# Eight-core hybrid decoder block: the conv gate's projection with tokens as stationary side, between the halves of the keys, and idle products ahead of the transposes

## The chip, the cores and the metric

The kernel runs on one Trainium2 chip, on all 8 cores, as one program without communication between the cores. The metric is the device time in microseconds of the slowest core. Before the change three runs gave 335.97 to 337.13 us, with a median of 336.91.

## The reference

One layer of a decoder block on 512 tokens of width 1024, in float32:

```python
h = rms_norm(x, g_mix)
q, k, v, g_ret, u_val, u_gate, gate_a, gate_b = split(h @ w_in)
A = (silu(g_ret) * group_norm(retention(rot(q), rot(k), v))) @ w_ret_proj
c = u_val * sigmoid(u_gate)                     # 512 channels
B = silu(layer_norm(causal_depthwise_conv31(c))) @ w_conv_proj + b
x = x + (sigmoid(gate_a) * A + sigmoid(gate_b) * B) @ w_out
x = x + peer_ffn(rms_norm(x, g_ffn))            # 8 heads, top 16 of 128 x 128 experts each
return rms_norm(x, g_final)
```

For the change only the line with `u_val * sigmoid(u_gate)` and its place among the other projections of `h` matter. The expert layer gathers, for each token and head, 16 rows of two tables of 16384 x 1024.

## The kernel before, in words

**Split.** Each core owns 64 tokens and reads a window of 512 tokens that ends with its own: keys and values need all 512, the convolution the last 96, everything else the last 64. All matrix products are float32. Each float32 product stands in the trace as two records, a transpose as one.

**Stages.** The window is loaded as four tiles of 128 tokens (`xr`). TensorE transposes each tile in two halves of four (`window`, L452), VectorE copies them to `xT` with the norm's weights (L898). The tile with the own tokens comes first, then the query's product (`Q`), the spreading of the reciprocal norms (`RB`), the conv value `UV`, the other three tiles, the two rotary tables (`CS`, L484), the conv gate `UG`, the two halves of the keys (`K`, L494), the gates `GR` and `GA` (L426), the scores (`SC`, L509), the product of scores and tokens (`G`, L520), the output of the retention (`RO`, L545), then `GB`, the projections `PA` and `PB`, `WO`, the queries `QT0` to `QT3` of the expert layer, and the ranking of the experts. From the first ranks on, POOL gathers expert rows (8 KB each, 128 rows at a time, 64 tiles, 8 slots, L858), VectorE takes their dot products (L1191) and TensorE adds them up (L650).

**Order.** Every engine has its instructions in an order written by hand. TensorE counts the finished jobs in one semaphore, so `JOBS` (L99 to L106) has to list them in the order of its program: `done(engine, job)` waits for that count. The eight banks of PSUM are handed out in a ring along this list.

**Queues.** The weights are loaded by SyncE's queue in blocks of 1 MB (`LOADS`, L83) into ten slots of 8 KB per partition, and four extra ones (`LOAD_SLOT`, L128). A block whose slot was used before waits, in the queue's order, until the job that read the old block is done (L354), and everything behind it waits too. The own tile of x goes through ScalarE's queue. Issued before any wait are the two halves of Q's block with the parameters between them, `UV`'s two blocks, the rope tables, three tiles of x, the constants, and the blocks of index 3 to 9. `UG` has the indices 3 and 4, `K` has 5.

**The convolution.** `UV` and `UG` give channels on partitions: the weights are the stationary side, 128 x 128 at a time, and the 96 tokens of `xT` are the moving side (`columns`, L399), 32 products each. VectorE multiplies both by the reciprocal norms (`conv_in`, L929), ScalarE takes the sigmoid of the gate (L725), VectorE multiplies them into `cpad` (L947). Then come 31 rounds of 4 taps (L953, L956; 128 x 64 each). VectorE's order is: rounds 0 to 2, the rotation and masking of the queries (L964 to L972), rounds 3 to 19, the four scaled score tiles `scm` (L985) that `G` waits for, rounds 20 to 30. The channel mean `CM` of the taps stands on TensorE between `G` and `RO` (L534), and `CV` of the squares after the first part of `GB`.

**POOL** rotates the keys: for each half, as soon as ScalarE has copied it out of PSUM (L727), two products with the rotary tables (L841), then two combinations (L843, L844).

**Idle products.** `warm(n)` (L462) issues `n` products of 128 x 256 on zeros into a bank that nobody reads then: `WARM[0]` = 5 of them ahead of the own tile's transposes, `WARM[1]` = 5 between these and `Q`.

```python
        pe.wait_ge(warm_in, 1)
        warm(WARM[0])
        pe.wait_ge(ident_done, 2)
        window(WT - 1)
        warm(WARM[1])
        pe.wait_ge(xT_done, 2)
        columns("Q", 1, xT[:, :, SEQ - T:], T)
```

## Time and profile before

| | us |
|---|---|
| median of three runs | 336.91 (335.97 to 337.13) |
| the profiled execution, its own time | 335.94 |
| span of its slowest core, core 4 | 334.1 |
| spans of its eight cores | 331.5 to 334.1 |
| TensorE busy on core 4 | 266.0 (80% of the span) |
| VectorE busy | 183.0 (55%) |
| ScalarE busy | 56.2 (17%) |
| POOL busy | 75.1 (22%) |
| DMA | 106.89 MB, mean 320 GB/s |

The profile is of one execution, and of its slowest core where no other is named. Times count from the first instruction of the span. "PE" is TensorE's products, "DVE" VectorE, "ACT" ScalarE, "SP" SyncE. The device time is somewhat longer than the span. The chain of waits is followed back from the last instruction: at each step to what released it. Of the span, 43% of this chain lies on TensorE and 41% on DMA, the latter nearly all in the gathers of the expert rows.

### The profile page before, as it was taken

The page shows a single profiled execution, that of the slowest core. Times are in us where ns is not written, and L with a number is a line of the kernel's source. Part 1 is how long each engine was busy: PE and PEld are TensorE (multiplying, and loading weights), DVE is VectorE, ACT ScalarE, POOL GpSimd, SP SyncE. Part 2 cuts the span into 40 slices and gives each one's busy share as a digit, 9 for nine tenths or more (in the row PEclk, how much of TensorE's full clock was granted, in tenths as well). Part 3 has the DMA queues.
Part 4 walks back from the last instruction along what each step waited for, and adds up shares of the span by engine and source line. Part 5 has one row for each costly group of instructions (what it writes and reads, how often), then busy time and mean ns, then how long its engine had stood idle before and what let it go on. Part 6 is the DMA issues. An engine that isn't in the chain of part 4 may idle for free.

```text
span 334.1 us, 4589 instructions; the slowest of 8 cores (331.5 to 334.1 us)
## 1 busy us (share of the span) xinstructions
PE 266.0 (80%) x1598; PEld 126.4 (38%) x1598; DVE 183.0 (55%) x694; ACT 56.2 (17%) x113; POOL 75.1 (22%) x98
## 2 busy tenths in 40 slices
PE   5999999999999889579686786586666685667774
PEld 3898644688345545123241231212211211212110
DVE  0225499991411486787549854796543443443452
ACT  1442004024500341320022000120000000000003
POOL 2000036000030054223222253232332323224100
PEclk9999999999999989877998797877976979778776
DMA  7999999999999989999999999999999999999991
GB/s 157 313 337 332 331 340 341 331 343 339 321 341 337 334 282 292 334 324 340 334 332 346 321 336 344 332 335 334 333 322 347 333 340 329 330 343 339 339 307 46
DMA packets 15922, 106.89 MB, mean 320 GB/s; under 512 B 1782, under 2 KB 2294, under 8 KB 3612
## 3 DMA queue, kind: packets, MB, share of 16 engines
q0 software_dynamic: 9504, 67.11, 59.8%
q1 hardware_dynamic: 6108, 38.83, 35.1%
q10 hardware_dynamic: 288, 0.66, 0.7%
q8 instruction: 13, 0.21, 0.2%
q14 instruction: 9, 0.07, 0.1%
HBM read 106.33 MB, written 0.26 MB: 319 GB/s over the span
## 4 chain that ended last, share of the span: by engine, by line
PE 43%; DMA 41%; DVE 8%; issue 3%; POOL 2%; ACT 1%; POOLq 0%; DVEq 0%; ACTq 0%
DMA rows<-table,idx 34%; PE psum L426 10%; PE psum L650 6%; PE psum L414 5%; DMA rows<-table,last_idx 5%; DVE rows L1191 4%; PE psum L520 4%; PE psum L494 4%; PE psum L441 3%; PE psum L641 3%; DMA xr<-xw 2%; POOL rows L858 2%; PE psum L458 1%; PE psum L545 1%; PE psum L509 1%
## 5 line engine op out<-in xcount | busy, mean ns | idle before, releaser
L1191 DVE SCALAR_TENSOR_TENSOR rows<-rows,psum 128x1024 f32<-128x1024 f32 x64 | 78.1, 1221 | 64.0 <-DMA rows<-table,idx 58.0
L641 PE MATMUL psum<-hsplit,sel 64*128 64x512 f32 x256 | 53.4, 505 | 51.3 <-DVEq L886 51.2
L858 POOL DMA_INDIRECT rows<-table,idx x62 | 58.6, 945 | 148.7 <-PE psum L650 117.2
L650 PE MATMUL psum<-rows,wide_w 128*32 128x512 f32 x512 | 83.0, 776 | 3.2 <-DMA rows<-table,last_idx 2.0
L641 PEld LDWEIGHTS psum<-hsplit,sel 64*128 64x128 f32 x256 | 22.6, 216 | 97.0 <-DVEq L886 89.7
L800 ACT ACTIVATE ge<-dots 128x2 f32<-128x2 f32 (+1 forms) x34 | 6.9, 203 | 160.5 <-DVE rows L1191 160.4
L650 PEld LDWEIGHTS psum<-rows,wide_w 128*32 128x32 f32 x512 | 15.8, 130 | 46.9 <-issue 33.9
L956 DVE SCALAR_TENSOR_TENSOR cacc<-cpad,prm,cacc 128x64 f32<-128x64 f32 x120 | 30.2, 329 | 0.1
L414 PEld LDWEIGHTS psum<-xT,wslot 128*128 128x128 f32 x160 | 18.2, 192 | 0.8 <-issue 0.8
L414 PE MATMUL psum<-xT,wslot 128*128 128x96 f32 (+1 forms) x160 | 18.4, 275 | 0.0
L426 PE MATMUL psum<-wslot,hT 128*64 128x512 f32 (+1 forms) x96 | 18.0, 524 | 0.0
L426 PE MATMUL psum<-wslot,hnT 128*64 128x256 f32 x128 | 15.9, 401 | 0.1
L841 POOL TENSOR_TENSOR ktmp<-kraw,cs 128x512 f32<-128x512 f32 x4 | 5.2, 1319 | 46.4 <-ACT kraw L700 46.4
L1204 DVE TENSOR_TENSOR wide_w<-ge,gm 128x16 f32<-128x16 f32 (+1 forms) x34 | 6.4, 187 | 15.9 <-ACT ge L800 15.9
L520 PE MATMUL psum<-scm,xr 128*128 128x256 f32 x64 | 14.0, 379 | 0.0
L494 PE MATMUL psum<-xT,wslot 128*128 128x512 f32 x32 | 13.9, 593 | 0.0
L520 PEld LDWEIGHTS psum<-scm,xr 128*128 128x128 f32 x64 | 12.2, 190 | 1.6
L426 PEld LDWEIGHTS psum<-wslot,hnT 128*64 128x64 f32 x128 | 9.2, 145 | 7.4 <-issue 3.4
L851 POOL CAST sel<-pair 128x64 fp32r<-128x64 f32 x16 | 2.9, 235 | 36.6 <-issue 36.6
L898 DVE TENSOR_TENSOR xT<-psum,prm 128x512 f32<-128x512 f32 x8 | 5.5, 691 | 9.8 <-PE psum L458 8.8
L1136 DVE SCALAR_TENSOR_TENSOR picked<-cst,pf,cande 128x54 bf16<-128x54 f32 (+1 forms) x56 | 10.8, 256 | 0.0
L426 PEld LDWEIGHTS psum<-wslot,hT 128*64 128x64 f32 x96 | 6.7, 137 | 9.2 <-issue 8.1
(186 smaller groups left out, 227.7 us busy)
## 6 DMA issues: line engine op xcount, KB each, us to landing
wslot<-weights SPq DMA_DIRECT2D x33, 1024.0 KB, 19.3
xr<-xw SPq DMA_DIRECT2D x3, 512.0 KB, 15.9
wslot<-weights SPq DMA_DIRECT2D x2, 512.0 KB, 8.5
keyT<-keys SPq DMA_DIRECT2D x1, 1024.0 KB, 10.4
rows<-table,idx POOLq DMA_INDIRECT x62, 18.3
xr<-xw ACTq DMA_DIRECT2D x1, 512.0 KB, 8.0
cst<-consts SPq DMA_DIRECT2D x1, 173.0 KB, 15.2
thin_rope<-rope SPq DMA_DIRECT2D x1, 144.0 KB, 14.4
```

The source lines that it names most:

```text
L414: mm = pe.matmul(b[:, t * n:(t + 1) * n], w[:, c, :], rhs[:, c, :], start=(c == 0), stop=(c == DC - 1))
L426: mm = pe.matmul(b[half * T:(half + 1) * T, 0:n], lhs(c), w[:, q, half * n:(half + 1) * n], start=(c == 0), stop=(c == chunks - 1))
L441: mm = pe.matmul(b[half * T:(half + 1) * T, 0:2 * P], lhs(c), w[:, half * HD + piece * 2 * P:half * HD + (piece + 1) * 2 * P], start=(fres ...
L494: mm = pe.matmul(b, w[:, c, :], xT[:, c, :], start=(c == 0), stop=(c == DC - 1))
L520: mm = pe.matmul(b[:, j * H * T:(j + 1) * H * T], xr[:, mt, c * P:(c + 1) * P], scm[:, mt, :], start=(mt == 0), stop=(mt == WT - 1))
L641: mm = pe.matmul(psum[:, BANK["BC", g][half], :], sel[tok, g % NT, :], hsplit[tok, part, :], start=(part == 0), stop=(part == 1))
L650: mm = pe.matmul(psum[q * 32:(q + 1) * 32, ACC, :], wide_w[:, g % Z_SLOTS, th, NT - 1 - n:NT - 1 - n + T // 2], rows[:, slot, 1, half * HD ...
L800: act.activation(ge[:, batch.start:batch.stop], dots[:, batch.start:batch.stop], ACT.Gelu).then_inc(gelu_done, 1)
L858: pool.indirect_dma_start(rows[:, g % G_SLOTS, :, :].rearrange("p a d -> p (a d)"), None, table, bass.IndirectOffsetOnAxis(idx[:, g // SNT ...
L956: ins = dve.scalar_tensor_tensor(cacc[:, ch, :], src, PR("dww", ch * TAPS + k), cacc[:, ch, :], ALU.mult, ALU.add)
L1136: n_k = step(dve.scalar_tensor_tensor(picked[:, k, 0:n], C("iota")[:, 0:n], pf[:, s, k:k + 1], cande[:, s, 0:n], ALU.is_equal, ALU.mult, a ...
L1191: dve.scalar_tensor_tensor(u, u, 1.0, psum[:, b:b + 2, :].rearrange("p b d -> p (b d)"), ALU.mult, ALU.mult, accum_out=dots[:, g:g + 1]).t ...
```

## The change

The gate's projection is turned round: the tokens of the last tile (128 columns of `xT`) are the stationary side and the weights, stored in chunks of 512 columns, the moving side, 8 products of 128 x 512. Its result has tokens on partitions. ScalarE takes the sigmoid right from PSUM, with the reciprocal norm of each token as its scale, into `sg`, which moves to another place in SBUF. TensorE then transposes `sg` in four pieces (`GT`), and VectorE multiplies the value by them, read from PSUM, into `cpad`. The order on TensorE becomes: half 0 of the keys, the gate, three chunks of half 1 of the keys, `GT`, the other five chunks. The loads and their slots follow: the keys' block is loaded first. The mean `CM` moves behind `RO`. The idle products are 14 ahead of the transposes and 2 behind them. The load of the parameters goes ahead of that of Q's first half.

```diff
--- before.py
+++ after.py
@@ -80,7 +80,7 @@
 ROWP_AT, N_ROWP = offsets(ROWP)
 
 
-LOADS = [("Q", 0), ("UV", 0), ("UV", 1), ("UG", 0), ("UG", 1), ("K", 1)]
+LOADS = [("Q", 0), ("UV", 0), ("UV", 1), ("K", 1), ("UG", 0), ("UG", 1)]
 LOADS += [(job, part) for job, n in [("GR", 2), ("GA", 4)] for part in range(n)] + [("RO", 0), ("RO", 0)]
 LOADS += [(job, part) for job, n in [("GB", 4), ("PA", 2)] for part in range(n)] + 2 * [("PB", 1)] + 4 * [("WO", 1)]
 LOADS += [(f"QT{s}", part) for s in range(STAGES) for part in range(2)]
@@ -91,14 +91,15 @@
 LATE_SLOTS = 8
 G_SLOTS = 8
 Z_SLOTS = 8
-WARM = (5, 5)
+GATE_AT = 3
+WARM = (14, 2)
 SINGLES = 4
 BATCHES = [range(g, g + 2) for g in range(0, TILES - SINGLES, 2)] + [range(g, g + 1) for g in range(TILES - SINGLES, TILES)]
 
 
 JOBS = [("XT", 2 * WT - 2), ("XT", 2 * WT - 1), ("Q", 0), ("RB", 0), ("UV", 0), ("UV", 1)]
-JOBS += [("XT", i) for i in range(2 * WT - 2)] + [("CS", 0), ("CS", 1)] + [("UG", 0), ("UG", 1), ("K", 0), ("K", 1), ("GR", 0), ("GR", 1)]
-JOBS += [("GA", i) for i in range(4)] + [("SC", 0), ("SC", 1)] + [("G", i) for i in range(4)] + [("CM", 0), ("RO", 0)]
+JOBS += [("XT", i) for i in range(2 * WT - 2)] + [("CS", 0), ("CS", 1)] + [("K", 0), ("UG", 0), ("UG", 1), ("GT", 0), ("K", 1), ("GR", 0), ("GR", 1)]
+JOBS += [("GA", i) for i in range(4)] + [("SC", 0), ("SC", 1)] + [("G", i) for i in range(4)] + [("RO", 0), ("CM", 0)]
 JOBS += [("GB", 0), ("CV", 0), ("GB", 1), ("GB", 2), ("YT", 0), ("GB", 3)]
 JOBS += [("PA", 0), ("PA", 1), ("PB", 0), ("PB", 1), ("MT", 0), ("MT", 1), ("WO", 0), ("WO", 1)]
 JOBS += [("HT", 0), ("HT", 1), ("QT0", 0), ("QT0", 1), ("FX", 0), ("FX", 1), ("FS", 0), ("FS", 1), ("MS", 0)]
@@ -125,7 +126,7 @@
 
 SLOT_KB = [64 + 8 * w for w in range(W_SLOTS)] + [16, 24, 32, 0]
 SLOT_OPEN = {10: ("GR", 0), 11: ("GR", 0), 12: ("SC", 1), 13: ("G", 3)}
-LOAD_SLOT = [0, 1, 2, 3, 4, 5, 6, 7, 8, 9, 0, 1, 2, 3, 4, 5, 10, 11, 8, 9, 0, 1, 6, 7, 12, 13, 2, 3, 4, 5, 0, 1, 6, 7]
+LOAD_SLOT = [0, 1, 2, 3, 4, 5, 6, 7, 8, 9, 0, 1, 2, 4, 5, 3, 10, 11, 8, 9, 0, 1, 6, 7, 12, 13, 2, 3, 4, 5, 0, 1, 6, 7]
 LOAD_AFTER, LOAD_NTH = [], []
 for _i, _w in enumerate(LOAD_SLOT):
     _same = [i for i in range(_i) if LOAD_SLOT[i] == _w]
@@ -194,6 +195,7 @@
     scm = at("scm", [P, WT, H * T], 48)
     hs = at("hs", [P, DC, H * T], 52)
     cs = at("cs", [P, 2, SEQ], 60)
+    sg = at("sg", [P, CH * P], 56)
 
     wslot = [at(f"wslot{w}", [P, 2 * DC * P], kb) for w, kb in enumerate(SLOT_KB)]
     at_kb = 64 + 8 * LATE_SLOTS
@@ -226,7 +228,6 @@
     picked = at("picked", [P, TOPK, NCAND], top[0], BF16)
     equal = at("equal", [P, RANKS, CAND_8], top[0])
     val = more("val", [P, CH, CW])
-    sg = more("sg", [P, CH, CW])
     cpad = more("cpad", [P, CH, CW])
     qraw = more("qraw", [P, 2, T])
     qrot = more("qrot", [P, 2, T])
@@ -318,7 +319,7 @@
     qrow_done, qT_done, sc_done, exp_done, gelu_done = (sem(n) for n in ("qrow_done", "qT_done", "sc_done", "exp_done", "gelu_done"))
     sqf_done, rtf_done, fin_act = sem("sqf_done"), sem("rtf_done"), sem("fin_act")
 
-    warm_in, ones_in, qraw_done, val_done, ug_done = (sem(n) for n in ("warm_in", "ones_in", "qraw_done", "val_done", "ug_done"))
+    warm_in, ones_in, qraw_done, val_done, cpad_done = (sem(n) for n in ("warm_in", "ones_in", "qraw_done", "val_done", "cpad_done"))
     xT_done, r2_done, diag_done, rb_done, hT_done, qz_done, conv_done, scm_done = (sem(n) for n in ("xT_done", "r2_done", "diag_done", "rb_done", "hT_done", "qz_done", "conv_done", "scm_done"))
     cc_done, cvar_done, gvar_done, cn_done, yrow_done, mix_done = (sem(n) for n in ("cc_done", "cvar_done", "gvar_done", "cn_done", "yrow_done", "mix_done"))
     x1_done, hnT_done, rst1_done, hn_done, lo_done, exp_in, spread_done = (sem(n) for n in ("x1_done", "hnT_done", "rst1_done", "hn_done", "lo_done", "exp_in", "spread_done"))
@@ -357,8 +358,8 @@
         def load_x(tt):
             sp.dma_start(xr[:, tt, :], xw[tt * P:(tt + 1) * P, :]).then_inc(x_in[tt], 16)
 
+        sp.dma_start(prm[:, :], params).then_inc(prm_in, 16)
         sp.dma_start(wslot[0][:, 0:D], weights[0][:, 0:D]).then_inc(q_left_in, 16)
-        sp.dma_start(prm[:, :], params).then_inc(prm_in, 16)
         sp.dma_start(wslot[0][:, D:], weights[0][:, D:2 * D]).then_inc(w_in[0], 16)
         load(1)
         load(2)
@@ -482,17 +483,33 @@
         for w in range(2):
             b = start(("CS", w))
             end(pe.matmul(b, thin_rope[:, 2 * SEQ:], thin_rope[:, w * SEQ:(w + 1) * SEQ], start=True, stop=True))
-        columns("UG", 2, xT[:, :, SEQ - CW:], CW)
-
-        load = FIRST_LOAD["K"]
-        weights_in(load)
+        def key_half(j, chunks):
+            w = w_slot(FIRST_LOAD["K"], 2)[:, j, :].rearrange("p (c m) -> p c m", c=DC)
+            for c in chunks:
+                mm = pe.matmul(bank(("K", j)), w[:, c, :], xT[:, c, :], start=(c == 0), stop=(c == DC - 1))
+            return mm
+
+        weights_in(FIRST_LOAD["K"])
         pe.wait_ge(xT_done, 2 * WT)
-        for j in range(2):
-            b = start(("K", j))
-            w = w_slot(load, 2)[:, j, :].rearrange("p (c m) -> p c m", c=DC)
-            for c in range(DC):
-                mm = pe.matmul(b, w[:, c, :], xT[:, c, :], start=(c == 0), stop=(c == DC - 1))
+        start(("K", 0))
+        end(key_half(0, range(DC)))
+
+        b = start(("UG", 0))
+        for part in range(2):
+            load = FIRST_LOAD["UG"] + part
+            weights_in(load)
+            w = w_slot(load, HC)
+            for q in range(HC):
+                c = part * HC + q
+                mm = pe.matmul(b, xT[:, c, SEQ - P:], w[:, q, :], start=(c == 0), stop=(c == DC - 1))
             end(mm)
+
+        start(("K", 1))
+        key_half(1, range(GATE_AT))
+        pe.wait_ge(sg_done, 1)
+        transposes(("GT", 0), sg)
+        end(key_half(1, range(GATE_AT, DC)))
+
         def own(c):
             return hT[:, c, T:]
 
@@ -528,10 +545,6 @@
         def channel_sum(job, src):
             b = start((job, 0))
             end(pe.matmul(b[:, 0:2 * P], mean512[:, :], wide(src[:, :, :]), start=True, stop=True))
-
-        pe.wait_ge(pair_done, 3)
-        pe.wait_ge(conv_done, TAPS * CH)
-        channel_sum("CM", cacc)
 
         b = start(("RO", 0))
         pe.wait_ge(hs_done, DC)
@@ -546,6 +559,9 @@
                                    start=(c == 0), stop=(c == DC - 1))
         end(mm)
 
+        pe.wait_ge(pair_done, 3)
+        pe.wait_ge(conv_done, TAPS * CH)
+        channel_sum("CM", cacc)
         project_part("GB", own, DC, 4, HD, 0)
         pe.wait_ge(csq_done, 1)
         channel_sum("CV", csq)
@@ -721,11 +737,13 @@
         for w in range(2):
             copy_out(("CS", w), cs[:, w, :]).then_inc(cs_done, 1)
             free(("CS", w), cs_done, w + 1)
-        act.wait_ge(ug_done, 1)
-        act.activation(wide(sg[:, :, :]), wide(sg[:, :, :]), ACT.Sigmoid).then_inc(sg_done, 1)
         for j in range(2):
             copy_out(("K", j), kraw[:, j, :]).then_inc(kraw_done, 1)
             free(("K", j), kraw_done, j + 1)
+            if j == 0:
+                done(act, ("UG", 1))
+                act.activation(sg[:, :], bank(("UG", 0)), ACT.Sigmoid, scale=rst3).then_inc(sg_done, 1)
+                free(("UG", 0), sg_done)
         copy_out(("GR", 1), wide(gs[:, :, :]), ACT.Silu, n=2 * P).then_inc(gs_done, 1)
         free(("GR", 0), gs_done)
         copy_out(("GA", 3), sa[:, :], ACT.Sigmoid).then_inc(sa_done, 1)
@@ -924,15 +942,11 @@
         for part in range(2):
             dve.tensor_tensor(hT[:, 4 * part:4 * part + 4, :], xT[:, 4 * part:4 * part + 4, SEQ - P:], bc(rrow[:, :], 1, 4), ALU.mult).then_inc(hT_done, 1)
 
-        def conv_in(job, dst, signal):
-            done(dve, (job, 1))
-            dve.tensor_tensor(dst[:, :, :], bank((job, 0))[:, 0:CH * CW].rearrange("p (c n) -> p c n", c=CH), bc(rrow[:, P - CW:], 1, CH), ALU.mult).then_inc(signal, 1)
-            free((job, 0), signal, 1)
-
-        conv_in("UV", val, val_done)
+        done(dve, ("UV", 1))
+        dve.tensor_tensor(val[:, :, :], bank(("UV", 0))[:, 0:CH * CW].rearrange("p (c n) -> p c n", c=CH), bc(rrow[:, P - CW:], 1, CH), ALU.mult).then_inc(val_done, 1)
+        free(("UV", 0), val_done, 1)
         for tt in range(WT - 1):
             window(tt)
-        conv_in("UG", sg, ug_done)
         dve.wait_ge(sq_done, WT)
         inverse_square(slice(0, WT - 1))
 
@@ -943,8 +957,9 @@
         dve.tensor_tensor(cmask[:, :, :], bc(rd[:, WT - 1, :], 2, T), bc(C("causal"), 1, H), ALU.mult).then_inc(cmask_done, 1)
 
         dve.wait_ge(val_done, 1)
-        dve.wait_ge(sg_done, 1)
-        after(dve.tensor_tensor(wide(cpad[:, :, :]), wide(val[:, :, :]), wide(sg[:, :, :]), ALU.mult))
+        done(dve, ("GT", 0))
+        dve.tensor_tensor(cpad[:, :, :], val[:, :, :], bank(("GT", 0)).rearrange("p (c n) -> p c n", c=CH)[:, :, P - CW:], ALU.mult).then_inc(cpad_done, 1)
+        free(("GT", 0), cpad_done, 1)
 
         def tap(k):
             for ch in range(CH):
@@ -1307,7 +1322,7 @@
 
     w_in = a["w_in"][0]
     q, k, v, g_ret, u_val, u_gate, gate_a, gate_b = np.split(w_in, [256, 512, 1024, 1536, 2048, 2560, 3584], axis=1)
-    every = [pairs(halves(q)), pairs(u_val), pairs(u_gate), pairs(halves(k)), chunks(g_ret, 4), chunks(gate_a, 2), chunks(v, 4), chunks(gate_b, 2),
+    every = [pairs(halves(q)), pairs(u_val), pairs(halves(k)), chunks(u_gate, 4), chunks(g_ret, 4), chunks(gate_a, 2), chunks(v, 4), chunks(gate_b, 2),
              chunks(a["w_ret_proj"][0], 2), chunks(a["w_conv_proj"][0], 2), chunks(turns(a["w_out"][0]), 2)]
     every += [chunks(turns(w), 4) for w in np.split(a["w_query"][0], STAGES, axis=1)]
     params = [cols(a["rms_mix_g"][0]), cols(turns(a["rms_ffn_g"][0])), cols(a["conv_ln_g"][0]), cols(a["conv_ln_b"][0]),
```

## Rows read from the trace of the kernel before

**Rows 1.** The list of cores: span and mean granted TensorE clock.

```profile
core 4: 334.1 us, clock 0.888
...
core 7: 331.5 us, clock 0.906
```

**Rows 2.** The page, part 2: DMA share in tenths and GB/s, 40 slices.

```profile
DMA  7999999999999989999999999999999999999991
GB/s 157 313 337 332 331 340 341 331 343 339 321 341 337 334 282 292 334 324 340 334 332 346 321 336 344 332 335 334 333 322 347 333 340 329 330 343 339 339 307 46
```

**Rows 3.** Windows on core 4: busy us by engine, clock, DMA share, GB/s.

```profile
120.00:122.00 2.00, 1.10 (x4) 0.22 (x3) 1.82 (x15) 0.98 (x2) 1.52 (x2) 1.00 0.84 320
122.00:124.00 2.00, 1.99 (x10) 0.73 (x10) 1.86 (x17) 1.13 (x2) 1.49 (x2) 0.72 0.53 139
122.00:128.00 6.00, 5.99 (x32) 3.00 (x34) 5.72 (x40) 2.49 (x4) 4.66 (x5) 0.72 0.86 264
```

**Rows 4.** The chain of waits of core 4: start us, us, what.

```profile
14.48 3.52 PE psum L414 x32
...
25.39 2.62 PE psum L458 x24
...
29.92 7.32 PE psum L414 x64
37.24 13.76 PE psum L494 x32
51.00 10.47 PE psum L426 x64
61.47 3.65 PE psum L509 x16
65.12 13.81 PE psum L520 x64
78.94 0.43 PE psum L530 x2
79.37 0.54 issue
...
83.62 1.72 PE psum L426 x8
...
120.18 1.13 POOL rows L858
```

**Rows 5.** Core 7 in time order, TensorE and POOL: start us, us, engine, line.

```profile
26.72 7.38 PE L414 MATMUL psum<-xT,wslot 128*128 128x96 f32 x64
...
117.04 1.13 POOL L858 DMA_INDIRECT rows<-table,idx  x1 [23.64 <-DVE idx L1156]
```

**Rows 6.** VectorE of core 4 in time order, and one row of ScalarE.

```profile
26.14 4.88 DVE L898 TENSOR_TENSOR xT<-psum,prm 128x512 f32<-128x512 f32 x6
...
39.02 0.55 DVE L947 TENSOR_TENSOR cpad<-val,sg 128x384 f32<-128x384 f32 x1
...
44.14 19.84 DVE L956 SCALAR_TENSOR_TENSOR cacc<-cpad,prm,cacc 128x64 f32<-128x64 f32 x68
63.89 0.75 DVE L985 TENSOR_TENSOR scm<-psum,rd 128x256 f32<-128x256 f32 x2
...
66.06 8.71 DVE L956 SCALAR_TENSOR_TENSOR cacc<-cpad,prm,cacc 128x64 f32<-128x64 f32 x44
...
80.44 0.42 ACT L740 ACTIVATE csq<-cc 128x256 f32<-128x256 f32 x1 [0.62 <-DVE cc L995]
```

**Rows 7.** TensorE of core 4 in time order, the first two groups.

```profile
1.25 4.64 PE L464 MATMUL psum<-hs 128*128 128x256 f32 x10 [1.25 <-DVE hs L888]
8.94 1.94 PE L458 MATMUL psum<-cst,xr 128*128 128x128 f32 x8 [3.05 <-DMA xr<-xw]
```

**Rows 8.** VectorE's taps in 51.75 to 57, and POOL's last rotation step.

```profile
L956 DVE SCALAR_TENSOR_TENSOR cacc<-cpad,prm,cacc 128x64 f32<-128x64 f32 x5 | 5.4, 1149 | 0.0
...
55.71 1.32 POOL L844 TENSOR_TENSOR krot<-ktmp 128x512 f32<-128x512 f32 x1
```

## The prediction

> **What bounds the kernel now.** I read the list of cores first: core 4 is the slowest at 334.1 us, core 7 the fastest at 331.5 [rows 1]. The profiled execution took 335.94 us, 1.84 more than core 4's span, and the median of the runs is 336.91. My sum is made on core 4, against 335.94, and the difference is then put on the median. What this kernel can show against no change is 0.3%, about 1.0 us.
>
> Then the slices of the page: the DMA engines are full from the second slice to the last but one [rows 2]. Windows around the start of the expert gathers show the only hole: a share of 0.84 in 120 to 122 us and 0.53 in 122 to 124 [rows 3]. The weights have run out there and the rows have not begun to flow. So there are two stages. Up to the first gather, issued by POOL at 120.18 [rows 4], the end is set by a chain on TensorE; after it by bytes. On core 4 the second stage takes 334.1 - 120.18 = 213.9 us from the first issue, and with the DMA empty at its start a later first issue moves the end one for one. An earlier one gains only until the hole is closed. Core 7 tells how much is hidden while weights are still in the queue: its first gather is 3.14 us earlier [rows 5] and its end 2.6 [rows 1], so 0.5 of 3.1.
>
> The chain of waits shows the first stage: TensorE without a break from 14.48 to 78.94, by Q, the convolution's value, transposes, rope, gate, keys, GR and GA, scores (SC) and G [rows 4]. VectorE is read in time order beside it. It makes the convolution's input (cpad) at 39.02, and the scaled scores (scm) that G reads stand behind twenty of the 31 tap rounds in its stream: they begin at 63.89, and SC ends at 65.12 [rows 4, 6]. The slack of VectorE is thus 1.2 us.
>
> **The idle products.** The 5 products at 1.25 took 4.64 us, 0.93 each; the first transposes at 8.94 took 1.94 for 8, after 3.05 us of idleness, where 24 later ones take 2.62 [rows 4, 7]. That is half rate (1.2 instead of 2.4 GHz) and full rate; a 256-column product at full rate is 13.81/32 = 0.43 us, G's. Nine more products in front: from 5.9 us they end at 5.9 + 9 x 0.43 = 9.8 at full rate, at 13.7 if half rate lasted. I take 9.7, since the part that was slow in the other bursts was 3 to 5 us. X was there at 8.94, so the transposes start 0.8 late, take 0.9 instead of 1.94, and end at 10.6. VectorE's copies go at 4.88/6 = 0.81 each [rows 6]: two of them from the first half's end at 10.2 reach 11.9; two products (0.9) end before. Q starts at 11.9 instead of 14.48: **-2.6**, from +1.8 (half rate up to Q) to -2.8. The parameters' DMA goes ahead of Q's first half, which is issued 0.4 us later; it has two more microseconds before it is read than that, so nothing.
>
> **To the first half of the keys.** Q, RB and value take 25.39 - 14.48 = 10.91, to 22.8; transposes and rope 4.53, to 27.3 [rows 4]. Before, the gate stood here and read the own tokens only. The keys read all of xT, whose copies took 5.63 from the end of the value product (25.39) to 31.02 [rows 4, 6]: 28.5 now. TensorE waits **1.2** there. The keys' block has the queue place of the gate's first one, which core 7 used at 26.72, right behind the rope's products [rows 5]; so nothing more, though up to 1.4 if it lands only at core 4's 29.92.
>
> **Keys and gate.** A product of 512 columns is 13.76/16 = 0.86 us. Keys half 0: 8, to 35.4. Gate: 8 x 0.86 = 6.9 instead of 32 in 7.32 (**-0.4**), to 42.3. Three chunks of half 1 (2.6) to 44.9; ScalarE's sigmoid over 512 columns, under 0.9 if its square of 256 took 0.42 [rows 6], is hidden by them. Four transposes at 2.62/24 = 0.11 (**+0.4**), to 45.3; five chunks to 49.6 [rows 4]. GR, GA 10.47, to 60.1; SC 3.65, to **63.8**, 1.4 earlier than before. POOL rotates each half when it is copied out: the second moves with the keys' end (51.0 to 49.6), the first is 8.7 us earlier (keys half 0 ended at 44.1). Two of the later weight blocks now wait in SP's queue for the gate's blocks, to 38.8 and 42.3, instead of 33.5 and 37.2, with every block behind them. What hides it is the backlog: the DMA is full in all those slices [rows 2], and the 16 MB issued before them (13 blocks of 1.05 MB, x and the constants) last to about 50 us at 0.33 MB per us [rows 2].
>
> **VectorE.** cpad starts at 45.4 instead of 39.02, 6.4 later. From there to the end of the 68 taps before scm it took 63.98 - 39.02 = 24.96. POOL's rotations slow it: in the 5.25 us of the second one, which ended at 57.03, the taps took 1.15 each, 5 of them, where 44 take 8.71 undisturbed, 0.198 each [rows 6, 8]. So 68 taps would be 13.5 and were 19.84: 6.4 lost. The second rotation's share is 5.3 - 5 x 0.198 = 4.4 and stays; the other 2.0 are the first one's, which now falls into VectorE's idle time. That makes 24.96 - 2.0 = 22.9, to 68.3, and the first scm 0.4 later: **G starts at 68.7 instead of 65.12, +3.6**, and TensorE stands idle for 4.9 us. The price of the gate's new place is here. With none of the loss by POOL it would be -0.8, with all of the old one +5.6. The Trainium skill ("SBUF — State Buffer", the two physically separate sides) has the pair of ports that VectorE and GpSimd share as an exclusive lock, whose loser fully blocks. The row shows nearly that; by the page alone all 5.3 would be lost, and the sum would be 0.9 us higher.
>
> **After it.** G restarts after 4.9 us of idleness. At 8.94 an idleness of 3.05 was followed by half rate [rows 7]; at 122, after a stretch with PE busy for 1.10 of 2, the clock stood at 0.72 over six us [rows 3], a loss of 1.7 us. I take **+1.7**, bounds 0 and 2.4 (the 4.8 us of the beginning at half rate). Then the conv's mean (CM, 0.43), which covered part of a wait of 0.97 for ScalarE's last G copy (0.43 and 0.54 of issue), goes behind RO: **+0.4** [rows 4]. The taps' last 44 end near 79, before G, so CM never waits; CM's product csq came 1.5 us after it (80.86 - 79.37) and GB's first part takes 1.72, so CV does not wait either [rows 4, 6]. All the rest to the gathers shifts whole. Weights for QT1 to QT3 and the keys of the experts are issued as much later, and are still ahead of their use.
>
> **Sum**: 3.6 + 1.7 + 0.4 = **+5.7** (the -2.6, +1.2, -0.4 and +0.4 are inside the 1.4 by which SC ends earlier, and all of that is swallowed). First gather at 125.9, core 4's span 339.8, the execution 341.6, on the median **342.6**. The other cores lose more, as the products level their starts, but have no more weights in the queue then, so they only catch up with core 4.
>
> **Rivals.** *The clock holds* (0.20): G goes on at full rate. For it: the 0.54 at 79.37 did no harm. Against: 4.9 is longer than any idleness in this stage. +4.0: 340.9; with 0.5 hidden by weights in the queue and some sizes better, 339.3.
> *The clock falls at the keys as well* (0.16): transposes, the rope's products and 1.2 us of waiting follow each other. Before, the same stretch without the wait did no harm. 1.7 more on keys, cpad, taps and G: 344.3. The Trainium skill ("TensorE: Matmul & The Clock Gate", Part 4) says of the array's transpose mode that it doesn't count as PE-busy the same way; rows 4 show no fall after such transposes by themselves, and only the added wait could make it one.
> *VectorE is in time* (0.11): if scm came before 63.8, 4.5 us earlier than I find, SC's gain of 1.4 less CM's 0.4 would reach the gathers: -1.0, 335.9, on the edge of what can be told. It decides at taps of 0.13 us instead of 0.198, which no row shows. 0.06 faster, 0.05 same.
> *The lateness is hidden in the DMA* (0.03, same): the hole in rows 3 speaks against it.
> The forecast has 0.50. Together: slower 0.86, same 0.08, faster 0.06. The range goes from 339.3, the low end of the first rival, to 344.6, just over the second.
>
> **What the profile after would show.** Right: Q near 11.9 on all cores; keys at 28.5 behind VectorE's xT; gate before 42.3; cpad at 45.4; G's first product near 68.7 with some 4.9 us of idleness, released by scm; half rate for the first microseconds of G; RO behind a wait of 1 us; first gather at 125.9; a DMA hole of some 5 us before it. Wrong: if G follows SC at once, if scm is written before 64, or if the end moves by less than the first gather.

## The result and the profile after

The changed kernel took a median of 348.6 us over six runs (345.81 to 352.64), the kernel before 336.61 beside it (335.97 to 338.41). Three of its six executions took 345.81 to 346.18 us; their ratio to the kernel before is 1.028, with a 95% interval of 1.0252 to 1.0308, which is 9.4 us on 336.61. The prediction gave 342.6 us and a range up to 344.6. Slower was right; the size was not: 5.7 us forecast, 9.4 measured.

In many runs of the experiments, of the kernel before too, two to six cores of the chip held a granted clock of 0.81 from about 60 us on or earlier and mostly ended 10 us or more later, so the experiments are read on the other cores, called cores with full clock, and whole times are compared only where none was held.

The profiled execution took 346.18 us; the cores' spans were 340.7 to 343.9, core 3's the longest. Part 2 of its page, 40 slices:

```profile
PE   8998999679899998859987689668777776777762
...
PEclk9998999969999998885688668676857766878699
DMA  7999999999975996999999999999999999999991
```

Against [rows 2] the DMA has two holes now, in the slices 12 and 13 (95 to 112 us) and in the 16th (129 to 138), and TensorE's share falls to 6 and 7 tenths in the eighth and ninth. The chain of waits of core 3 (start us, us, what):

```profile
28.74 8.79 PE psum L489 x16
...
46.98 0.45 PE psum L450 x4
47.53 0.57 DVE cpad L961
...
52.84 16.75 DVE cacc L971 x65
...
70.28 0.35 DVE scm L1000
70.76 16.89 PE psum L537 x64
87.66 0.98 issue
88.63 3.71 PE psum L558 x64
92.35 0.63 PE psum L547 x2
92.97 1.87 PE psum L427 x8
...
129.77 1.13 POOL rows L876
```

This answers to [rows 4]. The reader is to see five things. The first half of the keys took 8.79 us where eight products at full rate are 6.9. Behind the transposes of the gate (46.98) the chain leaves TensorE for VectorE: cpad, then taps, up to scm. G starts at 70.76 instead of 65.12 and takes 16.89 instead of 13.81. RO waits 0.98 us alone, and CM follows it. The first gather is issued at 129.77 instead of 120.18, 9.6 us later, and the span is 9.8 us longer (343.9 against 334.1).

TensorE of core 3 in time order at the start: 14 idle products, the transposes of the own tile, two products, Q.

```profile
1.26 8.06 PE L465 MATMUL psum<-hs 128*128 128x256 f32 x28 [1.26 <-DVE hs L906]
9.16 1.04 PE L459 MATMUL psum<-cst,xr 128*128 128x128 f32 x8
...
11.45 3.79 PE L415 MATMUL psum<-xT,wslot 128*128 128x64 f32 x32 [0.39 <-DVE xT L916]
```

Against [rows 7] the transposes take 1.04 instead of 1.94 us, and Q starts at 11.45 instead of 14.48. Between the transposes and Q stand two products (10.03 to 11.06). On the eight cores Q starts at 11.2 to 12.7; before it was 11.2 to 14.7.

VectorE of core 3, the rows that answer to [rows 6]:

```profile
23.76 4.88 DVE L916 TENSOR_TENSOR xT<-psum,prm 128x512 f32<-128x512 f32 x6
...
47.53 0.56 DVE L961 TENSOR_TENSOR cpad<-val,psum 128x384 f32<-128x384 f32 x1 [17.62 <-PE psum L450]
...
52.76 17.52 DVE L971 SCALAR_TENSOR_TENSOR cacc<-cpad,prm,cacc 128x64 f32<-128x64 f32 x68
70.21 1.31 DVE L1000 TENSOR_TENSOR scm<-psum,rd 128x256 f32<-128x256 f32 x3
```

The last copy into xT ends at 28.64, and the keys start 0.10 later; their weights had landed at 27.60 (9.69 + 17.91 in the chain). So the wait of 1.19 us ahead of the keys is for xT. cpad comes at 47.53 instead of 39.02. From there to the end of the 68 taps it is 22.75 us instead of 24.96.

The clock and the DMA in windows of core 3 (busy us by engine with counts, PEclk, DMA share, GB/s):

```profile
28.70:30.00 1.30, 1.26 (x2) 0.77 (x3) 0.94 (x4) 0.00 (x0) 0.00 (x0) 0.51 1.01 328
30.00:32.00 2.00, 2.00 (x3) 0.74 (x3) 0.00 (x0) 0.00 (x0) 0.00 (x0) 0.50 0.99 332
...
68.00:70.70 2.70, 0.00 (x0) 0.00 (x0) 2.70 (x14) 0.00 (x0) 0.00 (x0) 0.81 1.06 358
...
72.00:74.00 2.00, 2.00 (x6) 1.55 (x6) 2.00 (x11) 0.00 (x0) 0.00 (x0) 0.50 1.02 332
...
76.00:78.00 2.00, 2.00 (x10) 1.71 (x9) 2.00 (x12) 0.67 (x2) 0.00 (x0) 0.87 0.95 340
...
104.00:106.00 2.00, 2.00 (x12) 0.78 (x10) 0.69 (x1) 0.00 (x0) 2.00 (x13) 1.00 0.00 0
...
130.00:132.00 2.00, 1.14 (x7) 0.42 (x7) 1.82 (x16) 0.98 (x2) 1.73 (x2) 0.81 0.04 16
```

The granted clock is 0.5 behind the wait for the keys (which ended at 28.74; it was 1.00 from 26.0 to 28.7, and 0.96 in 32 to 34). It falls a second time within the wait for scm, is 0.50 through the first part of G, and rises in 76 to 78. At 104 to 106 us the DMA did nothing at all, and nothing waited for it; at 130 to 132 its share was 0.04, with the first gather just issued.

### The profile page after: what moved, and what is told of

It is laid out like the page before. It is cut to its first block, busy times and chain, and to the rows that moved or that the text cites. A ratio compares the mean times of both kernels' runs of the same rounds, so it can differ in the third digit from the quotient of the medians.

```text
span 343.9 us, 4526 instructions; the slowest of 8 cores (340.7 to 343.9 us)
## 1 busy us (share of the span) xinstructions
PE 278.9 (81%) x1566; PEld 127.9 (37%) x1566; DVE 179.9 (52%) x693; ACT 56.4 (16%) x113; POOL 75.2 (22%) x98
## 4 chain that ended last, share of the span: by engine, by line
DMA 43%; PE 32%; DVE 15%; issue 3%; SPq 2%; POOL 2%; ACT 1%; POOLq 0%; DVEq 0%; ACTq 0%
DMA rows<-table,idx 32%; PE psum L427 7%; PE psum L666 6%; DVE cacc L971 6%; DMA rows<-table,last_idx 5%; DMA wslot<-weights 5%; PE psum L537 5%; DVE rows L1206 4%; PE psum L489 3%; PE psum L442 3%; PE psum L657 3%; PE psum L504 2%; DVE picked L1151 2%; POOL rows L876 1%; SPq L359 1%
## 5 line engine op out<-in xcount | busy, mean ns | idle before, releaser
L876 POOL DMA_INDIRECT rows<-table,idx x62 | 58.7, 947 | 148.7 <-PE psum L666 118.3
L666 PE MATMUL psum<-rows,wide_w 128*32 128x512 f32 x512 | 87.9, 818 | 3.2 <-DMA rows<-table,last_idx 2.2
L657 PE MATMUL psum<-hsplit,sel 64*128 64x512 f32 x256 | 54.4, 518 | 44.2 <-DVEq L904 43.9
L657 PEld LDWEIGHTS psum<-hsplit,sel 64*128 64x128 f32 x256 | 24.0, 226 | 91.8 <-DVEq L904 78.1
L971 DVE SCALAR_TENSOR_TENSOR cacc<-cpad,prm,cacc 128x64 f32<-128x64 f32 x120 | 27.9, 308 | 0.1
L537 PE MATMUL psum<-scm,xr 128*128 128x256 f32 x64 | 16.9, 434 | 4.9 <-DVE scm L1000 4.9
L427 PE MATMUL psum<-wslot,hT 128*64 128x512 f32 (+1 forms) x96 | 18.1, 525 | 0.0
L537 PEld LDWEIGHTS psum<-scm,xr 128*128 128x128 f32 x64 | 14.1, 222 | 7.7 <-issue 5.3
L489 PE MATMUL psum<-xT,wslot 128*128 128x512 f32 x32 | 16.0, 651 | 1.2 <-issue 1.2
L427 PE MATMUL psum<-wslot,hnT 128*64 128x256 f32 x128 | 16.4, 412 | 0.1
L1219 DVE TENSOR_TENSOR wide_w<-ge,gm 128x16 f32<-128x16 f32 (+1 forms) x34 | 6.4, 189 | 16.9 <-ACT ge L818 12.1
L427 PEld LDWEIGHTS psum<-wslot,hnT 128*64 128x64 f32 x128 | 9.3, 146 | 7.3 <-issue 2.4
L415 PE MATMUL psum<-xT,wslot 128*128 128x96 f32 (+1 forms) x96 | 11.2, 276 | 0.5 <-DVE xT L916 0.4
L415 PEld LDWEIGHTS psum<-xT,wslot 128*128 128x128 f32 x96 | 10.9, 192 | 1.1 <-DVE xT L916 0.8
L489 PEld LDWEIGHTS psum<-xT,wslot 128*128 128x128 f32 x32 | 6.6, 211 | 9.7 <-issue 9.7
```

The lines of the kernel that those rows point to most:

```text
L415: mm = pe.matmul(b[:, t * n:(t + 1) * n], w[:, c, :], rhs[:, c, :], start=(c == 0), stop=(c == DC - 1))
L427: mm = pe.matmul(b[half * T:(half + 1) * T, 0:n], lhs(c), w[:, q, half * n:(half + 1) * n], start=(c == 0), stop=(c == chunks - 1))
L489: mm = pe.matmul(bank(("K", j)), w[:, c, :], xT[:, c, :], start=(c == 0), stop=(c == DC - 1))
L537: mm = pe.matmul(b[:, j * H * T:(j + 1) * H * T], xr[:, mt, c * P:(c + 1) * P], scm[:, mt, :], start=(mt == 0), stop=(mt == WT - 1))
L657: mm = pe.matmul(psum[:, BANK["BC", g][half], :], sel[tok, g % NT, :], hsplit[tok, part, :], start=(part == 0), stop=(part == 1))
L666: mm = pe.matmul(psum[q * 32:(q + 1) * 32, ACC, :], wide_w[:, g % Z_SLOTS, th, NT - 1 - n:NT - 1 - n + T // 2], rows[:, slot, 1, half * HD ...
```

## The experiments

The measure that most of them are read by is the time **from Q's start to the first gather** on a core with full clock: on core 4 of the kernel before it is 120.18 - 14.31 = 105.9 us (14.31 is Q's record; the chain counts it from 14.48), and 105.9 on core 3 too. It leaves out when x arrived. In the changed kernel's core 3 it is 129.77 - 11.45 = 118.3, **12.4 longer**, of which the start gives 2.9 back. On all eight cores of the changed kernel it is 116.0 to 118.3; 0.4 of core 3's stands between the starts of Q and of the transposes behind the value's products, where cores 0 and 1 don't have it.

**Nine tap rounds ahead of scm (e1_taps).** In the changed kernel:

```diff
-        for k in range(3, 20):
+        for k in range(3, 12):
             tap(k)
...
-        for k in range(20, TAPS):
+        for k in range(12, TAPS):
             tap(k)
```

> The changed kernel with nine instead of seventeen tap rounds between the query's rotation and the scaled scores (rounds 3 to 11; 12 to 30 follow), same work. Theory: G's 4.9 us of idleness and the half rate behind it (G 16.9 instead of 13.8 us) come from the taps that stand ahead of scm on VectorE. Then G starts with the end of SC near 65.9, takes 13.8, the first gather comes near 121.7 instead of 129.8, and the time falls by about 8 us, to 338. Rival: the later weights and the hole in the DMA at 102 to 107 set the end; then the first gather moves but the time falls by less than 3 us. Rival: VectorE is late as a whole; then CM behind RO waits for the taps and most of the gain is lost there.

TensorE and the first gather of core 4, then VectorE of core 4:

```profile
28.73 8.80 PE L489 MATMUL psum<-xT,wslot 128*128 128x512 f32 x16 [1.20 <-issue]
...
62.11 3.72 PE L526 MATMUL psum<-qz,krot 128*128 128x256 f32 x16
...
65.67 13.98 PE L537 MATMUL psum<-scm,xr 128*128 128x256 f32 x64
...
121.76 1.14 POOL L876 DMA_INDIRECT rows<-table,idx  x1 [23.62 <-DVE idx L1171]
```

```profile
52.76 11.24 DVE L971 SCALAR_TENSOR_TENSOR cacc<-cpad,prm,cacc 128x64 f32<-128x64 f32 x36
...
66.77 14.99 DVE L971 SCALAR_TENSOR_TENSOR cacc<-cpad,prm,cacc 128x64 f32<-128x64 f32 x76
```

G starts right behind SC, 65.67, and takes 13.98. The first gather comes at 121.76 (121.5 to 122.1 on the six cores with full clock), 8 us before that of the changed kernel, and the spans of those cores are 332.7 to 333.9 instead of 340.7 to 343.9. The last taps end at 81.8, and CM, behind RO, does not wait for them. The theory holds with its number of 121.7, both rivals fall: the order of the taps alone carries 8 of the changed kernel's 12.4 us, as idleness (4.9) and as the half rate behind it (2.9).

**Idle products in front of G (e2_fill_g).**

```diff
+        warm(11)
         for q in range(4):
             b = start(("G", q))
```

> The changed kernel with 11 idle products (256 columns, some 4.75 us at full rate) between SC and G, which fill the wait for scm. Theory: the clock falls to half because TensorE idles; with the wait filled G takes 13.8 instead of 16.9 us at the same start of 70.8, and the time falls by 3 us, to 343. Rival: the half rate has another cause (the tiles or the load of the chip); then G still takes 16.9 and the time is the same within 0.5 us.

TensorE and the first gather of core 3:

```profile
66.02 4.91 PE L465 MATMUL psum<-hs 128*128 128x256 f32 x22
...
71.09 14.05 PE L538 MATMUL psum<-scm,xr 128*128 128x256 f32 x64 [0.16 <-DVE scm L1001]
...
127.25 1.14 POOL L877 DMA_INDIRECT rows<-table,idx  x1 [23.64 <-DVE idx L1172]
```

The wait for scm is as long as before (G starts at 71.09), but filled, and G takes 14.05 instead of 16.89. That is so on all six cores with full clock (14.05 on each). First gathers 125.7 to 127.3 instead of 128.4 to 129.8. The half rate behind the wait was caused by TensorE's idleness, and it cost 2.9 us on core 3. Over the cores of the changed kernel G took 15.74 to 17.02 us, so the cost was between 1.8 and 3.0.

**Idle products in front of the keys (e3_fill_k).**

```diff
+        warm(3)
         weights_in(FIRST_LOAD["K"])
         pe.wait_ge(xT_done, 2 * WT)
```

> The changed kernel with 3 idle products (1.3 us) between the rotary tables and the first half of the keys, which fill the wait of 1.2 us for xT. Theory: that wait together with the work ahead of it makes the clock fall at the keys; filled, the half takes 6.9 instead of 8.8 us on the cores that showed it (0 and 3), about 1.9 us earlier first gather there, and the same on cores 4 and 5, where it took 7.1. Time 1 to 2 us less. Rival: the fall belongs to transposes and rope products, filled or not; then the half still takes 8.8 on those cores and the time stays.

TensorE and the first gather of core 3, and for comparison core 4 of the changed kernel, whose keys did not fall:

```profile
27.25 1.56 PE L465 MATMUL psum<-hs 128*128 128x256 f32 x6
...
28.64 7.03 PE L489 MATMUL psum<-xT,wslot 128*128 128x512 f32 x16
...
68.88 16.29 PE L538 MATMUL psum<-scm,xr 128*128 128x256 f32 x64 [4.91 <-DVE scm L1001]
...
127.28 1.13 POOL L877 DMA_INDIRECT rows<-table,idx  x1 [23.63 <-DVE idx L1172]
```

```profile
29.65 7.10 PE L489 MATMUL psum<-xT,wslot 128*128 128x512 f32 x16 [1.20 <-issue]
```

In TensorE's rows of core 3 the three products end as the keys' first half starts, and it takes 7.03 us, on all eight cores. In the changed kernel it took 8.80 on four cores and 7.10 on the other four; with nine rounds alone (e1_taps) 8.80 on all eight, and with the wait for scm filled (e2_fill_g) on five of eight. The two kernels with the same three products below show 7.03 on all cores as well. So the fall at the keys hangs on 1.2 us of idleness. Which cores have it follows the time of Q's start: in these three profiles with the wait unfilled, all 17 cores whose Q started at 12.20 or earlier fell, and all 7 from 12.25 on did not. Q's start is not the cause by itself: with the start of before (f2_old_start, f3_taps_old_start) the early cores mostly kept the clock and the late ones mostly fell, and why is open. The cost is 1.8 us where it falls; the slowest first gather of the cores with full clock comes only 1.0 earlier with the wait filled (128.8 against 129.8), as the cores that fell had started earlier. In this run, from Q's start to the first gather core 3 has 115.7 instead of 118.3, but part of that is a shorter half rate in G (16.29).

**Both filled (g2_fills).**

> The changed kernel with both waits filled by idle products: 3 ahead of the keys and 11 ahead of G. Theory: the two falls of the clock are independent and add up, so cores with a full clock have keys half 0 in 7.0, G in 14.0 at the start of 68.9 to 69.9, and the first gather at 125 to 126 instead of 129 to 129.8; what is left against before is the idleness for scm. Time 4 to 5 us less than the changed kernel. Rival: the clock falls elsewhere instead, for the same number of microseconds.

TensorE and the first gather of core 4:

```profile
29.49 7.03 PE L489 MATMUL psum<-xT,wslot 128*128 128x512 f32 x16
...
64.65 4.91 PE L465 MATMUL psum<-hs 128*128 128x256 f32 x22
...
69.74 14.05 PE L539 MATMUL psum<-scm,xr 128*128 128x256 f32 x64 [0.18 <-DVE scm L1002]
...
125.92 1.13 POOL L878 DMA_INDIRECT rows<-table,idx  x1 [23.64 <-DVE idx L1173]
```

113.5 us from Q's start to the first gather on core 4, 7.6 above the kernel before: two half rates are gone, 4.8 us together against core 3 of the changed kernel and 4.5 against its core 0, and what stays is the wait for the keys, the idleness for scm and CM. First gathers 124.6 to 126.2 on the six cores, where the theory had 125 to 126. The clock did not fall elsewhere instead. This is close to the 125.9 of the prediction, which had taken one half rate of 1.7.

**Nine rounds and the keys' wait filled (g3_taps_fill).**

> The changed kernel with nine tap rounds ahead of scm and 3 idle products ahead of the keys. Theory: with both consequences of the late gate gone the first gather comes near 120 (121.9 with the nine rounds alone, less 1.9), so the time is that of before within 1 us: the start's gain of 2.5 us pays for the wait at the keys and for CM. Rival: a cost of the change that no run has separated yet; then 2 us or more above before.

TensorE and the first gather of core 7:

```profile
12.73 3.79 PE L415 MATMUL psum<-xT,wslot 128*128 128x64 f32 x32 [0.40 <-DVE xT L917]
...
29.77 7.03 PE L489 MATMUL psum<-xT,wslot 128*128 128x512 f32 x16
...
64.94 13.98 PE L538 MATMUL psum<-scm,xr 128*128 128x256 f32 x64
...
121.03 1.13 POOL L877 DMA_INDIRECT rows<-table,idx  x1 [23.64 <-DVE idx L1172]
```

121.03 - 12.73 = 108.3 us on core 7, 2.4 above before: 1.4 between the rope's products and the keys, where the idle products now stand (they end a little after the wait would), 0.1 in Q's products, which e4_start has alone, 0.1 from there to G, and 0.9 behind G. First gathers at 119.5 to 121.0, where they were 117.0 to 120.6, and spans of 331.3 to 332.5 where the kernel before has 329.7 to 333.0 on the cores with full clock. No difference can be seen, as the theory had it: repaired like this the change was not shown to gain or to cost anything.

**The start alone on the kernel before (e4_start, g4_start_again).**

```diff
-WARM = (5, 5)
+WARM = (14, 2)
...
+        sp.dma_start(prm[:, :], params).then_inc(prm_in, 16)
         sp.dma_start(wslot[0][:, 0:D], weights[0][:, 0:D]).then_inc(q_left_in, 16)
-        sp.dma_start(prm[:, :], params).then_inc(prm_in, 16)
```

> The kernel before with only the start of the change: 14 and 2 idle products, the parameters' load first. Theory: Q starts near 11.5 to 12.7 instead of 11.2 to 14.7, the slowest cores' first gather comes 2 to 3 us earlier, and the time falls only by what the hole in the DMA before the gathers gives, about 1 us (335.5). Rival: the end follows the first gather one for one, then it is 2.5 us less (334). Rival: the late transposes on the early cores cost as much as the others win, then no difference.

> The kernel before with the start of the change alone, a second time, in five rounds. Theory: the slowest core's Q comes 2 us earlier, and the end follows the first gather one for one (as the cores of the earlier runs suggest), so 2 us less than before. The prediction's view: the DMA's bytes bound the end, so 1 us less at most.

Core 3 of e4_start, Q and the first gather:

```profile
12.38 3.79 PE L414 MATMUL psum<-xT,wslot 128*128 128x64 f32 x32 [0.40 <-DVE xT L898]
...
118.34 1.13 POOL L858 DMA_INDIRECT rows<-table,idx  x1 [23.63 <-DVE idx L1156]
```

From Q's start to the first gather hardly anything changes (106.0 against 105.9), and Q starts at 11.1 to 12.6 on all cores: the slowest core with full clock issues its first gather at 118.3, and at 118.5 the second time, instead of 120.6. Whether the end follows is not settled. The spans of those cores were 328.6 to 333.5 and 328.1 to 331.2; the one undisturbed execution of the second time took 333.16 us, five of the kernel before on the same chip 333.15 to 334.53. That is between nothing and 1.4 us, so neither the 2 us nor the 1 us of the two views is refuted. It is the only part of the change that may gain, and no version was shown to beat the kernel before.

**The kernel before once more (f1_before).**

> The kernel before itself, once more, to have its profile on the chip of the three kernels beside it. Both theories: 334 to 337 us, no difference, first gathers between 117 and 121 us. If cores 0 and 1 show a granted clock of 0.81 from 60 us on here too, as they did in the runs with 14 idle products in front, then that fall has nothing to do with the change.

First gathers at 117.9 to 121.3 and spans of 329.7 to 333.0 on cores 4 to 7. Cores 0 to 3 had the clock of 0.81, so that doesn't come with the idle products. All six executions took 345.5 to 346.9 us for that reason, and not the 334 to 337 that was written down. Its early and its late cores have the same 211.5 to 211.8 us from the first gather to the end.

**The change with the start of before (f2_old_start).**

> The changed kernel with the start of before (5 and 5 idle products, Q's first half ahead of the parameters). Theory: everything up to the first gather shifts with Q's start, so the cores that gained 2 to 3 us at the start lose them again: G near 70 to 73, first gather 128 to 132.5, 1 to 3 us above the changed kernel. Rival: what the start gives is hidden behind the DMA; then it is as the changed kernel. Second question: whether the 0.81 on cores 0 and 1 comes with the nine more idle products; if so all cores agree here within 4 us.

On the four cores with full clock Q started at 10.2 to 15.4 and the first gather came at 125.0 to 133.2. From Q's start it is 117.7 us on core 3 (118.3 in the changed kernel), so the rest of the change hardly depends on the start; the first gather of the slowest core is 3.4 us later than with the new start (133.2 against 129.8). The theory had the direction, and its 128 to 132.5 was too narrow at both ends. Four cores had the 0.81 here too, with only five idle products in front.

**Nine rounds with the start of before (f3_taps_old_start).**

> The changed kernel with nine tap rounds ahead of scm and the start of before. Theory (the taps ahead of scm are the whole of G's lateness): G follows SC at once, no half rate behind it, first gather 2 us after that of before, time 1 to 3 us above it. Rival (a late conv always costs): 5 us or more above it.

123.87 - 14.28 = 109.6 us on core 4, whose keys fell to half rate (8.56), and 118.75 - 10.62 = 108.1 on core 5, whose keys did not (7.11): 3.7 and 2.3 above before. The theory's 2 us come out without the fall, and not where the keys fell, which the theory had left out.

**The turned gate in its old place (f4_gate_first).** Loads, slots and weights in the old order, the start of before; on TensorE:

```diff
-        weights_in(FIRST_LOAD["K"])
-        pe.wait_ge(xT_done, 2 * WT)
-        start(("K", 0))
-        end(key_half(0, range(DC)))
-
         b = start(("UG", 0))
         for part in range(2):
...
-        start(("K", 1))
-        key_half(1, range(GATE_AT))
+        weights_in(FIRST_LOAD["K"])
+        pe.wait_ge(xT_done, 2 * WT)
+        start(("K", 0))
+        key_half(0, range(GATE_AT))
         pe.wait_ge(sg_done, 1)
         transposes(("GT", 0), sg)
-        end(key_half(1, range(GATE_AT, DC)))
+        end(key_half(0, range(GATE_AT, DC)))
+        start(("K", 1))
+        end(key_half(1, range(DC)))
```

> The changed kernel with the start of before and the turned gate in the old place: gate, three chunks of keys half 0, the transposes of the gate, the rest of the keys; loads in the old order, seventeen rounds ahead of scm. Theory (the place costs, not the turned form): cpad some 0.5 us later or earlier than before, scm before the end of SC, no idleness ahead of G or at the keys, first gather within 1 us of before, same time as before within 1 us; 9 to 12 us less than the run with the gate between the halves. Rival (the turned gate itself costs, by its transposes, its sigmoid or its taps): at least 3 us above before.

TensorE of core 4 (gate, three chunks of keys, G), then cpad on VectorE:

```profile
29.91 7.13 PE L499 MATMUL psum<-wslot,xT 128*128 128x512 f32 x16
36.88 2.74 PE L489 MATMUL psum<-xT,wslot 128*128 128x512 f32 x6
...
65.71 14.05 PE L536 MATMUL psum<-scm,xr 128*128 128x256 f32 x64 [0.37 <-DVE scm L998]
```

```profile
40.17 0.56 DVE L959 TENSOR_TENSOR cpad<-val,psum 128x384 f32<-128x384 f32 x1 [7.82 <-PE psum L450]
```

No wait at the keys, no half rate, 0.37 us of idleness ahead of G: 121.87 - 14.38 = 107.5 us, 1.6 above before, 0.9 of it behind G. With the gate between the halves and the same start it was 117.7. So the place costs 10.2 us from Q's start to the first gather on a core whose keys fell (core 3 of f2_old_start) and 8.8 on one whose keys did not (its core 4, 116.3), and the turned form 0.7. The forecast of 1 us was short by the 0.9 of CM. It had also said that scm would be in time: cpad came 25.8 us after Q's start, 1.1 later than before and not 0.5, and the idleness of 0.37 follows from that.

**CM behind RO alone (g1_cm),** in the kernel before:

```diff
-        pe.wait_ge(pair_done, 3)
-        pe.wait_ge(conv_done, TAPS * CH)
-        channel_sum("CM", cacc)
...
+        pe.wait_ge(pair_done, 3)
+        pe.wait_ge(conv_done, TAPS * CH)
+        channel_sum("CM", cacc)
         project_part("GB", own, DC, 4, HD, 0)
```

> The kernel before with CM behind RO and nothing else. Forecast of the prediction: 0.4 us from G's start to the first gather. What the earlier runs suggest: 0.9 (56.1 instead of 55.2 us from G's start to the first gather in the kernels that have CM there, without half rate). If 55.6, the prediction's price holds and the other half comes from something else in the change; if 56.1, the move of CM alone makes it. Time: the same as before within the noise.

TensorE of core 1 from G on, and its first gather:

```profile
64.98 13.98 PE L520 MATMUL psum<-scm,xr 128*128 128x256 f32 x64
...
83.58 0.70 PE L530 MATMUL psum<-cacc,mean 128*128 128x256 f32 x2
...
84.21 1.94 PE L426 MATMUL psum<-wslot,hT 128*64 128x512 f32 x8
...
120.97 1.13 POOL L857 DMA_INDIRECT rows<-table,idx  x1 [23.63 <-DVE idx L1155]
```

From G's start to the first gather it is 120.97 - 64.98 = 56.0 us, and the same on all eight cores, against 120.18 - 64.96 = 55.2 before: 0.8. It all arises up to GB's first product: 84.21 - 64.98 = 19.2 against 83.42 - 64.96 = 18.5 before, in the same view. So the move of CM makes 0.8 of the 0.9, twice what was forecast, and neither of the two readings written down was exact. All cores had full clock in this execution: it took 334.61 us, five of the kernel before on the same chip 333.15 to 334.53, so no difference in time can be seen.

## Why the prediction was wrong, point by point

**The frame held.** The first stage ends with the first gather and the second does not change with it: 214.1 us from the first gather to the end in core 3, 213.9 in core 4 before. The cores with an early start lost more and ended with the others.

**The start held.** Q at 11.9 was forecast for all cores and was 11.2 to 12.7; the scatter comes from when the clock rose in the 14 products (they took 7.8 us on core 0, 9.4 on core 4).

**Keys: the step that failed first.** The wait of 1.2 us was forecast and measured (1.19, the half started at 28.74 against 28.5). "Keys half 0: 8, to 35.4" took full rate for granted, and the fall of the clock there was a rival with a chance of 0.16. It fell on four of eight cores, and the slowest core was one of them: +1.9. The 0.54 us at 79.37 and the same stretch without a wait [rows 4] were weighed against it, and neither is a wait of 1.2 us behind transposes. What the rows had shown of the clock after waits [rows 3, 7] should have set the chance higher, since the worst of eight cores sets the time: it is enough that one falls.

**VectorE held.** cpad to the end of the 68 taps: 22.9 forecast, 22.75 measured; the first rotation of POOL at 38.3 fell into VectorE's idle time, as said. Idleness of TensorE 4.9 forecast, 4.93 measured. The sentence on the shared pair of ports ("SBUF — State Buffer", the Trainium skill) is not decided more closely by this run.

**Half rate behind the idleness: mis-sized.** 1.7 us were taken, between bounds of 0 and 2.4, and it cost 2.9 (the records' 16.89 against 13.98), outside them. The 1.7 came from a stretch in the expert stage with a mean clock of 0.72 over six us [rows 3]. Here G ran at 0.50 until about 76.5 (0.87 in 76 to 78): 5.7 us of half rate, 2.9 us lost. "TensorE: Matmul & The Clock Gate" (the Trainium skill, Part 1, on oscillation) describes such a cycle, idleness, fall, and work at half rate until it recovers. The trace agrees at the wait of 4.9 us for scm. The waits in the page's example are several times as long as the 1.2 us ahead of the keys, and there the measurement decides: the clock fell after 1.2 us too, on four of eight cores. The page's remark in Part 4 on transposes was named for the keys; e3_fill_k shows that idleness was needed there, and no run here separates the part of the transposes.

**CM mis-sized.** 0.4 taken, 0.9 measured, of which 0.8 is CM's move by itself (g1_cm). The 0.4 was the product's length while it stood beside the wait (0.43); behind RO it takes 0.63 in the chain, and it starts 3.65 us after RO, where GB had started 3.51 after it. RO itself does not move: it starts 14.95 us after G in the kernel before, in g1_cm and in e1_taps, as the wait of 0.97 ended with ScalarE's copy in any case. The last 0.1 arises behind GB's first product. In the changed kernel csq ends 1.8 us after CM instead of 1.5, because cc starts 0.51 us after the reduction instead of 0.15, and CV waits for it; in g1_cm cc starts after 0.16. Why cc is late in the changed kernel no run here tells.

**DMA.** A hole of some 5 us right before the gathers was forecast. There are two: one from 95 to 107 us, behind blocks that waited in SyncE's queue until G (at 87.7), RO (at 92.4) and then two of the projections behind them (L427, at 97.5 and 104.9) had freed their slots, and one of some 3 us at the gathers. Neither had to be added to the chain: nothing on TensorE waited for weights there, as the prediction said of them.

**The sum.** First gather 125.9 forecast, 129.8 measured: +1.9 (keys), +0.2 (the keys' start), -0.1 (taps), +1.2 (G), +0.5 (CM), and 0.2 from reading G's start in two views. The range ended at 344.6, just over one rival; it had left out that the two falls come together with the real size of the second.

## What to carry to other kernels

A wait on TensorE is priced with the half rate behind it: here 1.2 us of waiting cost 1.8 more on half of the cores or on all, and 4.9 us cost 2.9 more, and the slowest of eight cores sets the time. Before a producer is moved later, look for what stands behind its product in the reader's stream and is waited for by others: here 68 taps stood ahead of four short operations, and taking 32 of them off gave back 8 us without less work. A small operation that filled part of a wait can cost more than its length there when it is moved out: here 0.8 us for a product of 0.43.

## What the runs showed of the hardware

Idle products kept the clock: three of them over a wait of 1.2 us gave 7.03 us for the keys' half on all eight cores, in three kernels, where without them it was 8.8 on 17 of the 24 cores of three other profiles, those whose Q had started by 12.20 us. Behind the short wait the fall came only as the work began again: the clock was 1.00 up to 28.7 us and 0.51 in the next 1.3; in the longer wait for scm it fell before the wait was over. Eleven over 4.9 us gave 14.05 instead of 16.9 (15.7 to 17.0 over the cores). Taps of VectorE went at 1.15 us each beside POOL's rotations and at 0.198 alone [rows 8, 6].
